# Turning the identity into an unused bank while TensorE waits at the start of four stages

### What is the reference?

```python
proj = h @ w_in[l]
qa, ka, va, qb, kb, vb, fb = jnp.split(proj, splits, axis=-1)
log_f = jax.nn.log_sigmoid(fb + b_f[l])
o_a = sliding_sink_attention(qa, ka, va, sinks[l], rel_bias, pos, is_real)   # 8 heads, window 128
o_b = forgetting_attention(qb, kb, vb, log_f, key_valid)                     # 8 heads, causal
mix = concatenate([o_a, o_b], -1) @ w_o[l]
h = layer_norm(DN_ALPHA * h + mix, ln1_g[l], ln1_b[l])
ffn = hierarchical_moe(h, ...)        # top-1 of 4 groups, top-2 of its 8 experts, SwiGLU 1024->512->1024
h = layer_norm(DN_ALPHA * h + ffn, ln2_g[l], ln2_b[l])
```

### Which lines change?

A helper issues transposes of the identity matrix into columns 0 to 127 of a PSUM bank that holds nothing at that time. They wait for nothing and signal nothing. They stand at the beginning of TensorE's program in four stages (90 in window, 20 and 30 in forget, 25 in mix, 100 in experts), and besides between the third and the fourth pair of scores of the first two tiles of the window stage (30 each) and after each of the five score rows of the first unit of the forget stage (15 each).

```diff
+def idle_turns(nc, bank, ident, count):
+
+    for _ in range(count):
+        nc.tensor.transpose(bank[:, 0:P], ident[:], ident[:])
...
 # window
+            idle_turns(nc, ps_o[1], ident, 90)
             pe.wait_ge(zeroed, 2)
 
             def body(n):
                 if is_tile(n):
                     for pair in range(3):
                         scores(n, pair)
+                    if n < 2:
+                        idle_turns(nc, ps_o[1], ident, 30)
                 if is_tile(n - 3):
...
 # forget
+            idle_turns(nc, ps_o[1], ident, 20)
             pe.wait_ge(cum_rows_in, 16)
             for b in range(BLOCKS):
...
             done.then_inc(cum_turned, 1)
+            idle_turns(nc, ps_o[1], ident, 30)
             pe.wait_ge(masks_ready, 3)
             pe.wait_ge(ones_ready, 3)
             for what, which in steps(0.8):
...
                 elif what == "scores":
                     scores(which)
+                    if which < rows_before[1]:
+                        idle_turns(nc, ps_o[1], ident, 15)
                 elif what == "tops":
                     turn_tops(which)
...
 # mix
+            idle_turns(nc, ps_router, ident, 25)
             turn_o(0, 0, 0)
             tiles(pe, body)
...
 # experts
+            idle_turns(nc, ps_y, ident, 100)
             turn_x(0, 0, 0)
```

### Where does the old version spend its time?

How to read it: one execution, slowest core, us unless ns; L and a number is a source line. 1 busy time by engine, 2 the same in 40 slices (tenths; PEclk the granted TensorE clock), 3 DMA queues, 4 the chain that set the end, 5 groups by cost and what they waited for, 6 DMA issues and landing times. The chain is left out here.

```text
span 2570.4 us, 35701 instructions
## 1 busy us (share of the span) xinstructions
PE 2255.2 (88%) x11310; PEld 1802.4 (70%) x11310; DVE 1700.1 (66%) x3003; ACT 1556.4 (61%) x2368; POOL 349.2 (14%) x448
## 2 busy tenths in 40 slices
PE   6989999668869999999979995499999999999970
PEld 5778888544547777777758884387888888788860
DVE  5223231166547888888743333798999999899976
ACT  4222241166638888778753332287888888788866
POOL 0111111100010000000000000122222222121211
PEclk9989999878969999999989997699999999999995
DMA  5544352242242222211033331599879778998837
GB/s 196 146 134 146 114 185 74 88 115 83 61 123 64 65 67 66 67 44 29 9 130 130 148 131 74 180 363 321 291 220 307 249 254 289 324 318 285 277 95 278
DMA packets 210017, 420.12 MB, mean 163 GB/s; under 512 B 36536, under 2 KB 86024, under 8 KB 209000
## 3 DMA queue, kind: packets, MB, share of 16 engines
q1 hardware_dynamic: 177368, 314.21, 35.8%
q0 software_dynamic: 32544, 104.58, 14.5%
HBM read 437.19 MB, written 86.39 MB: 204 GB/s over the span
## 5 line engine op out<-in xcount | busy, mean ns | idle before, releaser
L2420 DVE TENSOR_TENSOR moe_w_lo<-fetch_w_raw,moe_w_hi 128x1024 fp32r<-128x1024 f32 x376 | 435.6, 1219 | 12.5 <-ACT moe_w_hi L2349 12.4
L2349 ACT ACTIVATE moe_w_hi<-fetch_w_raw 128x1024 fp32r<-128x1024 f32 x376 | 369.1, 1054 | 79.4 <-DMA fetch_w_raw<-in_w_e_up_dram 39.4
L2474 PE MATMUL moe_ps_gu<-moe_w_hi,moe_xT_hi 128*128 128x512 f32 x736 | 293.3, 399 | 4.5 <-DVE moe_xT_lo L2431 4.5
L2476 PE MATMUL moe_ps_gu<-moe_w_hi,moe_xT_lo 128*128 128x512 f32 x736 | 289.4, 393 | 0.0
L2475 PE MATMUL moe_ps_gu<-moe_w_lo,moe_xT_hi 128*128 128x512 f32 x736 | 288.9, 392 | 0.0
L1395 ACT ACTIVATE fox_p<-fox_ps_t,fox_ncumT 128x512 f32<-128x512 f32 (+4 forms) x352 | 209.6, 596 | 118.2 <-PE fox_ps_t L1569 60.6
L1479 DVE TENSOR_TENSOR fox_p_lo<-fox_p,fox_p_hi 128x512 fp32r<-128x512 f32 (+4 forms) x352 | 199.6, 572 | 55.0 <-ACT fox_p_hi L1396 54.4
L1459 DVE CUSTOM_DVE_ANT_0 fox_ps_r<-fox_ps_r,fox_ncum 128x512 f32<-128x512 f32 (+4 forms) x352 | 198.2, 593 | 47.0 <-PE fox_ps_r L1539 25.9
L2426 DVE TENSOR_TENSOR moe_d_lo<-fetch_d_raw,moe_d_hi 128x1024 fp32r<-128x1024 f32 x184 | 213.1, 1220 | 10.7 <-ACT moe_d_hi L2357 8.4
L1396 ACT ACTIVATE fox_p_hi<-fox_ps_t,fox_ncumT 128x512 fp32r<-128x512 f32 (+4 forms) x352 | 207.8, 590 | 0.0
L413 ACT ACTIVATE proj_qk_out<-proj_ps_chunk 128x512 f32<-128x512 f32 x52 | 31.0, 598 | 269.8 <-PE proj_ps_chunk L623 254.6
(11 more groups left out here) (327 smaller groups left out, 5284.2 us busy)
## 6 DMA issues: line engine op xcount, KB each, us to landing
fetch_w_raw<-in_w_e_gate_dram SPq DMA_DIRECT2D x192, 512.0 KB
fetch_w_raw<-in_w_e_up_dram SPq DMA_DIRECT2D x192, 512.0 KB
fetch_d_raw<-in_w_e_down_dram SPq DMA_DIRECT2D x92, 1024.0 KB
proj_w_raw<-in_w_in_dram SPq DMA_DIRECT2D x24, 1024.0 KB, 5.2
proj_xt<-in_x_dram SPq DMA_DIRECT2D x16, 512.0 KB
h<-proj_hrow POOLq DMA_DIRECT2D x16, 512.0 KB, 3.4
win_q_raw<-qT SPq DMA_DIRECT2D x32, 256.0 KB, 4.1
mix_o<-o SPq DMA_DIRECT2D x16, 512.0 KB, 4.4
```

What stands on the lines that cost most here:

```text
L2349: nc.scalar.activation(w_hi[:, k], w_raw[:, k].rearrange("p j n -> p (j n)"), ACT.Copy).then_inc(gu_high, 1)
L2420: nc.vector.tensor_tensor(w_lo[:, k], w_raw[:, k].rearrange("p j n -> p (j n)"), w_hi[:, k].bitcast(F32), ALU.subtract).then_inc(gu_split, 1)
L2474: nc.tensor.matmul(out, xT_hi[:, slot, k], w_hi[:, k, cols], start=k == 0, stop=False)
L2476: done = nc.tensor.matmul(out, xT_lo[:, slot, k], w_hi[:, k, cols], start=False, stop=k == KT - 1)
```

### How long did it take before?

| | |
|---|---|
| median of 3 runs | 2567.87 us (2563.67 to 2568.36) |
| profiled execution | 2572.01 us, span 2570.4 us |
| TensorE matmuls, busy | 2255.2 us, 88% of the span |
| TensorE weight loads, busy | 1802.4 us, 70% |
| VectorE, busy | 1700.1 us, 66% |
| ScalarE, busy | 1556.4 us, 61% |
| mean granted clock of TensorE | 0.936 of full |
| wait of TensorE at the start of the window stage | 33.1 us |
| at the forget stage, the last part, for the cumulated gates | 13.95 us |
| at the mix stage, for the first rows of o | 10.2 us |
| at the experts stage, for the gathered rows | 11.94 us |

### Did it help?

Change in run time: +0.55%.

| | before | changed |
|---|---|---|
| median of 7 runs each | 2567.01 us (2561.44 to 2569.42) | 2577.98 us (2572.80 to 2587.24) |
| ratio, changed to before | | 1.0055, 95% interval 1.0036 to 1.0073 |
| span of the profiled execution | 2570.4 us | 2576.4 us |
| TensorE matmuls, busy | 2255.2 us | 2294.0 us |
| mean granted clock | 0.936 | 0.949 |

The change made the kernel slower, by 11.0 us between the medians and by about 14 us (9 to 19) by the ratio. The forecast was 2572 us, 4 us slower. TensorE's clock was higher on average and its busy time longer, and neither was of use. The profiled execution of the kernel before took 2572.01 us, more than its timed median. So the spans differ by 6.0 us only, and stretches of a stage tell more than the spans.

The account below looks back on a forecast made before the run. TensorE's work was taken to bound most of the kernel (88% busy), with chains of loads, splits and maxima where the change acts. Terms +6 +2 -2 = +6 us, shaded to +4: 2572 us, range 2563 to 2579.

Parts of the forecast that it names:

- what the turns were to give back: Window, mix, experts and forget stages: about half the window delay, -2 us for mix and experts, 2 us for an earlier clock.
- The direction and the chain in the forget stage: Forget stage: later turned maxima delay ScalarE's copy, the splits of head 0 queued behind it, and TensorE; 7 us pause remains.
- the forget term: Forget stage: turns add 3.3 and 8.2 us at full clock, about 2 us hide, rows run faster; counted +6 us.
- The 2 us taken off for an earlier full clock in the forget stage: Whole sum: +6 us shaded to +4 us, since the clock may rise earlier in the forget stage.
- The window term: Window stage: 30 turns hold back the last score pair 3.3 us or more, twice; full clock returns about half: +2 us.
- Mix and experts, -2 us: Mix: turns fit the wait, up to 2 us saved; experts: about 1.4 us overrun, 2.3 us saved at 2.4 GHz.
- The strongest other way: Forget stage: clock holds at 2.4 GHz from about 743 us, saving 7 us, for about 2562 us; faster overall given 0.18.

### Why the kernel got slower, and where the prediction was right and wrong

**The main cause.** The turns that were put between rows of scores delayed the chains that start two stages. TensorE had short waits close by (2.42 us in the window stage, 2.06 and 1.07 us in the forget stage), but other engines in turn waited for its next result. In the forget stage, 30 turns ahead of the first unit's score rows and 15 behind each of five rows moved the second unit's first row from 16.9 to 24.6 us after the turn of the gates, ScalarE's copy of the first unit's output from 39.7 to 46.7 us, and the whole stage (from that turn to ScalarE's last copy of output) from 589.3 to 599.3 us, 3.0 us of which are not the turns', as shown below. With the forget turns alone the kernel took 0.43% more (0.30 to 0.56%), about 11 us. In the window stage, 30 turns ahead of the last pair of scores in each of the first two tiles left VectorE idle for 3.57 and 2.79 us. With the window turns alone the kernel took 0.34% more (0.22 to 0.47%), about 9 us. With only the 235 turns that stand first in the four stages the ratio was 1.0003 (0.9991 to 1.0015), so neither those turns are the cause nor, as far as 235 of the 400 can show it, the number of added instructions. The two parts add up to 0.77% by their centres where the full change measured 0.55% (0.36 to 0.73%). The intervals overlap, and whether the parts overlap in truth as well stays open.

**The step that failed: what the turns were to give back.** The sum was +6 us for the forget stage, +2 us for the window stage after half of its delay had been given back by a full clock, -2 us for mix and experts, and another -2 us for a clock that rises earlier in the forget stage: +4 us in all. Each stage alone against the kernel before measured about +11 us with the forget turns and about +9 us with the window turns; the opening turns, those of mix and experts among them, measured nothing. None of the three amounts to be given back showed in a timed run, and the whole change cost about 14 us by the ratio.

**The direction and the chain in the forget stage: right.** The prediction said that ScalarE's copy of the turned maxima stands ahead of the splits of the rest of the first head, and so passes every delay on to TensorE. In the changed kernel ScalarE's idle time before that copy went from 5.17 to 13.34 us, and TensorE's pause behind it stayed at 6.94 us. With 30 instead of 15 turns behind each row, the second unit's first row came another 7.8 us later and the first unit's output 8.6 us, for 75 turns of 0.109 us each (8.2 us). The Trainium skill, "TensorE: Matmul & The Clock Gate", section "Architectural detail: the array is 16× 32×32, not 1× 128×128", says that ScalarE's and VectorE's queues are strictly first in, first out. The trace agrees: the splits begin at 741.25 us, right behind the copy of 740.64 us, though ScalarE was idle for 13.34 us ahead of that copy and the transfers had ended (DMA share 0.00 from 736 to 741 us).

**The size of the forget term: too small.** The prediction counted 6 us; the start of the stage lost 7.7 us, the whole stage 10.0 us. The 30 turns were summed at the full clock, 3.3 us, but took 5.2 us (724.73 to 729.92), since most of them ran at half. With the 75 turns behind the rows, some 7.9 us, that is 13.1 us where 11.5 us stood in the sum. Existing gaps (2.06 and 1.07 us) and faster rows gave back 5.0 us, which left the turned maxima 8.1 us later; their own turn at full clock saved the last 0.4 us. Of the stage's 10.0 us, 7.0 us stand at the first unit's output. The other 3.0 us arose at the seven changes from one head to the next, which took 82.2 us in all against 79.2 us before. They took 82.1 or 82.2 us also in four other kernels without turns behind the rows, so these 3.0 us are not the turns'. The profile of the kernel before had short changes, as the one with doubled row turns had.

**The 2 us taken off for an earlier full clock in the forget stage: wrong.** They were taken off although the prediction itself had the pause of 7 us remain and the clock fall. The clock of the changed kernel was 0.50 from 748 to 762 us, behind that pause, where the kernel before had 0.51 from 745 to 760 us.

**The window term: wrong.** It was put at +2 us, because turns at full clock later in the stage were to give back half. With the window turns alone the second tile was normalised 29.8 us after the first scores, against 23.0 us, and the last one 181.3 us against 174.5 us: the delay of 6.8 us stood to the end. In the profile of the changed kernel the stage lasted 174.2 us, no longer than before, which by itself would have acquitted the window turns. The timed runs did not: with the forget turns left out of the change the kernel was still 0.34% slower (0.21 to 0.46%), and that stage took 178.2 us. So the three profiles with turns between the scores have 174.2, 178.2 and 181.3 us, and the five without have 171.4 (three times), 174.0 and, the kernel before, 174.5 us. The longest without and the shortest with them happened to be the two that were compared first. Why the delay was made good in one of the three is not shown.

**Mix and experts, -2 us: not borne out.** The overrun was sized about right: the turn of the first rows began 15.5 us after the last products of the route stage began, against 14.0 us before, where 1.4 us were counted. The clock was full at the first products of the experts, as predicted. In the changed kernel it fell again after four products: products of 0.40 us became 0.63 us. In the kernel with the opening turns alone, behind the same wait of 2.37 us, it held, and the first group of products took 11.0 us instead of 13.4 us, which is the 2.3 us that the prediction hoped for; but there products of the next group took 0.63 us. In the mix stage of the changed kernel the clock fell after three products, too. From the first product of the experts to the end of the execution the three kernels with the 100 turns took 905.0 to 910.1 us and the five without 905.2 to 911.2 us, and with the opening turns alone the timed runs gained nothing (ratio 1.0003). In the timeline of TensorE of the changed kernel:

```profile
1666.32 0.50 PE L2488 MATMUL moe_ps_gu<-moe_w_hi,moe_xT_hi 128*128 128x512 f32 x1 [2.37 <-DVE moe_xT_lo L2445]
...
1667.11 0.40 PE L2488 MATMUL moe_ps_gu<-moe_w_hi,moe_xT_hi 128*128 128x512 f32 x1
1667.35 0.57 PE L2489 MATMUL moe_ps_gu<-moe_w_lo,moe_xT_hi 128*128 128x512 f32 x1
1667.71 0.63 PE L2490 MATMUL moe_ps_gu<-moe_w_hi,moe_xT_lo 128*128 128x512 f32 x1
```

**The strongest other way, 7 us gained from a full clock at the start of the forget stage: real, but not in this kernel.** With 40 turns in the pause behind the turned maxima, and none elsewhere, the stretch that had run at a clock of 0.51 ran at 1.00, the first unit was done 6.3 us sooner, and the kernel took 0.21% less (0.11 to 0.31%). The change had its turns ahead of the pause and left the pause itself empty. The Trainium skill, "TensorE: Matmul & The Clock Gate", section "What's actually happening", calls throttled the default state and activity what releases it. This run agrees, as 6.18 us of turns brought the clock from 0.50 to 1.00; the kernel before, at 0.51 while TensorE was busy for 14.57 of 15 us, does not. The same page, section "Part 4: PE-mode transpose", says that the full clock does not engage for transposes in TensorE's transpose mode. For the float32 turns of this kernel the measurement decides the other way: during 40 turns of the identity and nothing else on TensorE, the granted clock went from 0.50 (731 to 734 us) to 0.93 (734 to 737 us) and 1.00.

### What carries over to other kernels?

Filler work for TensorE paid here only in the pause that it filled nearly to its end (6.18 of 6.94 us), with dense work behind it. So look for the last pause before the dense work, not for the first wait of the stage. Before putting filler between two pieces of real work, ask who waits for the second piece: an engine that takes its instructions in order passes the delay on to everything behind it. A single profile can hide a loss of several us in a stage that varies by as much, so judge a part by timed runs and by stretches of the stage in several profiles, and find the point of the stage from which its profiles begin to differ.

### What did the runs show of the hardware that was not expected?

The half clock outlasted dense work for long. In the kernel before, TensorE was busy for 14.57 of 15 us (745 to 760 us) and was granted 0.51 on average; in the changed kernel it was busy for 13.57 of 14 us (748 to 762 us) at 0.50. Yet 40 turns of the identity, 6.18 us, brought the full clock, and it stayed full through the same work afterwards (1.00 from 745 to 760 us). What differs between the two kinds of work in this respect was not tried.

The forget stage, of 589 us, repeats to 0.1 us from the first to the last output of each head (60.0 us; 50.5 us for the last head) in all eight profiles. What varies is the change of head, between 10.4 and 13.6 us, and in the two profiles that were read for it (the kernel before and the changed one) TensorE's granted clock fell at each of the longer changes and at none of the shorter.

Turns of a 128 x 128 float32 identity ran back to back at about 0.11 us each at the full clock (100 of them in 11.11 us). The 235 turns that stand first in their stages had no price that the timing could show.
